# A choice of experts is split over two rounds: its first group of heads in the seventh, its other three in the eighth

## The diff under test

The constant PACE goes. The dense work of a stage is first listed in pieces with their units, so that the total is counted. The list is cut after the last part of the coming choice's first group. What stands ahead of the cut is woven into the first seven rounds; the rest (the three other groups of that choice) is woven into the eighth, which had only experts. The very first choice is cut in the same way: its rest leads the first stage, as it did.

```diff
-PACE = (296.0, 216.3, 243.3)
...
-    def together(until, total, *slow):
-        first, spent = at[0], 0.0
-        for gen in slow:
+    def pieces(*gens):
+
+        n, found = len(steps), []
+        for gen in gens:
             for units in gen:
-                spent += units or 1.0
-                upto(min(until, first + int((until - first) * spent / total)))
+                found.append((steps[n:], units or 1.0))
+                del steps[n:]
+            found.append((steps[n:], 0.0))
+            del steps[n:]
+        return found
+
+    def chosen_first(dense, t, l):
+
+        n = next(n for n, (part, _) in enumerate(dense) if ("pick", t, l, 0, 6) in part)
+        return dense[:n + 1], dense[n + 1:]
+
+    def together(until, dense):
+        first, spent, total = at[0], 0.0, sum(units for _, units in dense)
+        for part, units in dense:
+            steps.extend(part)
+            spent += units
+            upto(min(until, first + int((until - first) * spent / total)))
         upto(until)
...
-    c00 = choose(0, 0)
-    while ("pick", 0, 0, 0, 6) not in steps:
-        next(c00)
-    together(16 + 32 * 7, PACE[0], c00, hybrid(1), choose(1, 0))
-    upto(16 + 32 * 8)
-    together(16 + 32 * 15, PACE[1], mla(0), choose(0, 1))
-    upto(16 + 32 * 16)
-    together(16 + 32 * 23, PACE[2], mla(1), choose(1, 1))
-    upto(16 + 32 * 24)
+    now, later = chosen_first(pieces(choose(0, 0)), 0, 0)
+    for part, _ in now:
+        steps.extend(part)
+    for r, gens, t, l in ((7, (hybrid(1), choose(1, 0)), 1, 0), (15, (mla(0), choose(0, 1)), 0, 1),
+                          (23, (mla(1), choose(1, 1)), 1, 1)):
+        now, rest = chosen_first(pieces(*gens), t, l)
+        together(16 + 32 * r, (later + now) if r == 7 else now)
+        together(16 + 32 * (r + 1), rest)
```

## What the kernel has to compute

```python
def peer_ffn(h, w_q, sub_keys, u_tab, v_tab):
    ...
        q = (xc @ w_q).reshape(t, PEER_HEADS, 2, PEER_QDIM // 2)
        sc = jnp.einsum('thpc,hpnc->thpn', q, sub_keys).astype(jnp.float32)
        v_half, i_half = lax.top_k(sc, PEER_TOPK_HALF)
        cand = (v_half[:, :, 0, :, None] + v_half[:, :, 1, None, :]).reshape(t, PEER_HEADS, -1)
        cand_idx = (i_half[:, :, 0, :, None] * PEER_NKEYS + i_half[:, :, 1, None, :]).reshape(t, PEER_HEADS, -1)
        top_s, pos = lax.top_k(cand, PEER_TOPK)
        expert = jnp.take_along_axis(cand_idx, pos, axis=-1)
        g = jax.nn.softmax(top_s, axis=-1)
        u = u_tab[expert]
        act = jax.nn.gelu(jnp.einsum('thkd,td->thk', u, xc).astype(jnp.float32), approximate=False)
        w = (g * act).astype(xc.dtype)
        return jnp.einsum('thk,thkd->td', w, v_tab[expert])
...
    for i in range(DEPTH_2):
        h = rms_norm_2(x, attn_norm[i])
        j = i // 2
        if i % 2 == 0:
            x = x + even_mixer(h, cos64, sin64, hyb_w_in[j], hyb_w_out[j])
        else:
            x = x + mla_mixer(h, cos32, sin32, mla_w_in[j], mla_q_norm[j], mla_kv_norm[j],
                              mla_w_uq[j], mla_w_ukv[j], mla_w_out[j])
        h = rms_norm_2(x, ffn_norm[i])
        x = x + peer_ffn(h, peer_w_q[i], peer_sub_keys[i], peer_u[i], peer_v[i])
```

## The kernel as it stood

| | before |
|---|---|
| time, median of 3 runs | 2250.2 us (2249.06 to 2270.14) |
| the profiled execution's own time | 2253.09 us |
| its span | 2251.2 us |
| busy: TensorE, VectorE, GpSimd, ScalarE | 81%, 53%, 50%, 19% |
| time of the gathers' packets, share of 16 DMA engines | 62.7% |
| time of the other loads' packets, the same | 23.2% |
| HBM traffic | 321 GB/s over the span |

### Profiler output for the unedited kernel

One profiled execution on the slowest core, in us unless ns is written; L12 is line 12 of the kernel. 1 busy time (PEld: TensorE's weight loads), 2 busy tenths in 40 slices (PEclk: granted clock), 3 DMA queues, 4 the chain that ended last, 5 costly groups with the idle time before them and its releaser, 6 DMA issues.

```text
span 2251.2 us, 16914 instructions
## 1 busy us (share of the span) xinstructions
PE 1831.2 (81%) x5186; PEld 913.8 (41%) x5186; DVE 1199.2 (53%) x3112; ACT 431.3 (19%) x1050; POOL 1118.1 (50%) x1028
## 2 busy tenths in 40 slices
PE   3997999998389888985897888779879886677777
PEld 1465886455134334432343433334444332222223
DVE  6654431142895554785435468743454886444442
ACT  1022000112021222211222222111322211211111
POOL 0000000000566466675647667775576677777774
PEclk9967999987689999998899999999999999999999
DMA  9841665283799989997999999999999999999996
GB/s 349 305 158 57 206 200 183 81 279 131 276 354 354 393 313 348 402 381 271 360 373 375 360 403 402 360 349 370 388 344 378 382 355 365 354 388 409 410 409 269
DMA packets 255015, 722.94 MB, mean 321 GB/s; under 512 B 24559, under 2 KB 49743, under 8 KB 254287
## 3 DMA queue, kind: packets, MB, share of 16 engines
q0 software_dynamic: 147456, 536.94, 62.7%
q1 hardware_dynamic: 107470, 184.93, 23.2%
HBM read 720.74 MB, written 1.05 MB: 321 GB/s over the span
## 4 chain that ended last, share of the span: by engine, by line
PE 56%; DMA 17%; DVE 10%; POOL 7%; issue 5%; ACT 5%; SPq 1%; DVEq 0%; ACTq 0%
PE PS L549 16%; DMA gring<-in_peer_v_dram,sel_idx 14%; PE PS L729 12%; PE PS L730 11%; POOL gring L1527 7%; PE PS L661 7%; PE PS L492 3%; PE PS L634 2%; PE PS L598 2%; DVE gring L1386 2%; DMA gring<-in_peer_u_dram,sel_idx 2%; ACT diags L961 1%; PE PS L615 1%; DVE work L1194 1%; ACT work L918 1%
## 5 line engine op out<-in xcount | busy, mean ns | idle before, releaser
L1527 POOL DMA_INDIRECT gring<-in_peer_u_dram,sel_idx x512 | 565.3, 1104 | 790.2 <-DVE sel_g L1379 577.2
L1386 DVE CUSTOM_DVE_ANT_0 gring<-gring,hs 128x1024 f32<-128x1024 f32 x512 | 617.5, 1222 | 368.6 <-DMA gring<-in_peer_u_dram,sel_idx 367.8
L729 PE MATMUL PS<-gring,diags 128*128 128x512 f32 x1024 | 561.6, 631 | 307.9 <-ACT diags L961 165.2
L1527 POOL DMA_INDIRECT gring<-in_peer_v_dram,sel_idx x512 | 552.7, 1079 | 317.3 <-PE PS L730 222.6
L730 PE MATMUL PS<-gring,diags 128*128 128x512 f32 x1024 | 538.2, 608 | 0.0
L549 PE MATMUL PS<-wring,hTs 128*128 128x512 f32 (+3 forms) x968 | 411.5, 574 | 10.9 <-DMA wring<-in_hyb_w_in_dram 4.2
L729 PEld LDWEIGHTS PS<-gring,diags 128*128 128x128 f32 x1024 | 176.5, 194 | 599.7 <-ACT diags L961 318.3
L730 PEld LDWEIGHTS PS<-gring,diags 128*128 128x128 f32 x1024 | 199.8, 195 | 254.7 <-issue 254.7
L961 ACT ACTIVATE diags<-consts,acts 128x128 f32<-128x128 f32 x512 | 185.7, 395 | 466.7 <-PE PS L730 444.5
L549 PEld LDWEIGHTS PS<-wring,hTs 128*128 128x128 f32 x968 | 180.6, 196 | 220.5 <-issue 219.4
L661 PE MATMUL PS<-hTs,wring 128*128 128x256 f32 (+1 forms) x768 | 155.4, 366 | 1.9 <-DVE hTs L989 1.9
(11 more groups left out here) (177 smaller groups left out, 1103.6 us busy)
## 6 DMA issues: line engine op xcount, KB each, us to landing
wring<-in_peer_w_q_dram SPq DMA_DIRECT2D x32, 1024.0 KB, 13.1
wring<-in_w_ada_dram SPq DMA_DIRECT2D x24, 1024.0 KB, 9.9
wring<-in_w_up_dram SPq DMA_DIRECT2D x44, 512.0 KB, 5.1
wring<-in_hyb_w_in_dram SPq DMA_DIRECT2D x20, 1024.0 KB, 8.4
wring<-in_w_in_dram SPq DMA_DIRECT2D x10, 1024.0 KB, 8.3
wring<-in_w_down_dram SPq DMA_DIRECT2D x10, 1024.0 KB, 5.1
wring<-in_hyb_w_out_dram SPq DMA_DIRECT2D x8, 1024.0 KB, 17.1
gring<-in_peer_u_dram,sel_idx POOLq DMA_INDIRECT x512, 7.3
```

Source lines behind the costliest of these rows:

```text
L729: pe.e.matmul(ybank[0], d, row[i % NG][:, 0:512], start=first, stop=last)
L1386: e.tensor_tensor_reduce(row[i % NG], row[i % NG], h[t], 1.0, 0.0, ALU.mult, ALU.add, acts[:, c:c + 1]).then_inc(dotted, 1)
L1527: gp.e.indirect_dma_start(out=row[i % NG], out_offset=None, in_=table, in_offset=bass.IndirectOffsetOnAxis(ap=sel_idx[:, c:c + 1], axis=0) ...
```

## Forecast, written ahead of the run

The prediction took transfers to bound the kernel nearly everywhere: 27 us lost in the eighth rounds, against 16 us from the first stage's hole and 24 us from the seven rounds, a gain of 13 us to 2237 us, range 2208 to 2262.

## Timing with the edit

The edit cost 0.72% of the run time.

| | before | after |
|---|---|---|
| time, median of 18 runs each | 2252.7 us (2243.8 to 2270.1) | 2267.8 us (2258.6 to 2279.3) |
| ratio to before, 95% interval | | 1.0072 [1.0050, 1.0093] |
| the profiled execution's own time | 2253.1 us | 2259.4 us |
| its span | 2251.2 us | 2257.4 us |

The kernel is 0.7% slower, some 15 us, and above the forecast range. The profiled execution of after is one of its shortest, so the two traces show 6 of the 15 us.

What follows compares the result with a forecast made beforehand.

Steps and rivals of the forecast that it cites:

- The price of the eighth round: Eighth round of each stage: 16 dots (21 us) and three groups (42 us) need 63 us of VectorE, some 66 with waits.
- its transfers: Eighth round: gathers take 41 us and 6.3 MB more of weights 16 us, 57 us together.
- an excess of 9 us over the transfers: Eighth round: some 66 us where the transfers need 57, about 9 us lost in each of three stages, 27 us.
- The return of the seven rounds: First seven rounds: without the three groups, more gathers beside each other piece give back some 8 us a stage, 24 us.
- half of the gap: First seven rounds: perhaps half of the 3% to 5% by which their DMA share lies under 1.02 closes.
- The hole in the first stage: End of first stage: one group's choice runs after the last paired expert, at low DMA share; some 16 us given back.
- a limit by the transfers: Where the change acts: transfers bound the kernel nearly everywhere; stretches with dense work stand at DMA shares of 0.97 to 1.02.
- The way to the other side: Eighth round takes 80 us, seven rounds return only 16 us of weights: about 2275 us; slower by over 1% had 0.15.

## Review

### Why the prediction was wrong

The kernel's gathers run in rounds, and eight rounds are called a stage here; the change acts in three stages. The main cause of the slower time: with three of a choice's four groups woven in, each eighth round is limited by VectorE. It is busy 64 to 65 of 68 us there, the round took 43 before, and the seven rounds ahead give back less than that: 75.8 us are lost and 61.4 us won in the profiled executions. With only two groups moved, the eighth round takes 50 us and the kernel 0.9958 [0.9928, 0.9988] of the time before, against 1.0072 [1.0050, 1.0093] with three. Doubling a piece of the choice's VectorE work, 12.4 us in each eighth round, lengthened it from 68.7 to 81.9 us, so in that round's length VectorE's work is paid in full.

**The price of the eighth round was right, its transfers only by luck.** The forecast set 63 us of VectorE work and 66 us for the round; measured were 64 to 65 and 68. It counted an excess of 9 us over the transfers, 57 us with 6.3 MB of the three groups' weights. Those weights did not come: in the second stage the round moved 2.2 MB of the next layer's weights, and 20.3 MB of gathers where it had 15.8. At the 408 GB/s of gathers alone that is an estimated 55 us, near the forecast for another reason. With 11 us of VectorE's work left out, the round took 60 to 64 us at a DMA share of 0.91 to 0.95, which points to the transfers as the next limit, close behind.

**The return of the seven rounds is the step that failed.** The forecast said that they lose the three groups' weights, 16 us of transfers, and that with more gathers beside each other piece they close half of the gap between their DMA share and 1.02, some 8 us a stage: 24 us, and 40 in the first stage with its hole. The weights stayed: all eight loads of w_q, the choice's projection weights, were still issued in the seven rounds. And the gap didn't close: the share was 0.99 and 0.98 in the second and third stage before and 0.98 in both after. What left the seven rounds was less: in the second stage their transfers fell from 143.4 to 136.7 MB, at 378 and 376 GB/s, and 4.5 of the 6.7 MB are gathers that were only put off to the eighth round. The return was 23, 15 and 24 us, 61 for a forecast of 88. A part of the gap is new: the gathers now wait 8 to 10 us for the first group's choice at the end of the seven rounds, and the share falls to 0.46 and 0.41 for some 10 us in the second and third stage, with 0.99 ahead of that, and to 0.68 for 12.6 us in the first; before, the second stage had 0.97 there. What is left of the gap, and what the wait alone is worth, no run here shows.

**The hole in the first stage was mis-sized.** The forecast gave it 16 us, since a group's choice ran there with no expert beside it. With nothing but the count made exact (312.5 units, which the forecast had as 312.6, for 296) the kernel before took 0.9961 [0.9926, 0.9995] of its time, some 9 us less. The first stage, from the first choice to its sum, fell by 7 us. What took back the rest stays open.

**The seven rounds are not bound by the transfers alone.** The forecast read shares of 0.97 to 1.02 as a limit by the transfers, and gave the VectorE work that leaves them no worth of its own. The same doubling in the kernel before, where those groups lie in the seven rounds, cost 0.8%: 17 us (11 to 24 by the interval) for 37 us of added work. VectorE's work there costs about half its length.

**The way to the other side was named, with another mechanism.** The forecast's slower case was a round of 80 us, by picks, dots and turns that wait for each other, and 2275 us. The round took 68, with VectorE idle for some 4 us of it. The time rose because the seven rounds returned less than forecast. The new wait of the gathers looked like such a case; with the first group chosen 12 gathers earlier the wait was gone, the round still took 66.6 us, and the kernel stood at 1.0106 [1.0074, 1.0138]. With two groups moved the wait was gone too, so the gain of that kernel may hold a part of the wait's price; but the round's fall from 66.6 to 50.4 us, between two kernels that both lack the wait, is not the wait's.

The Trainium skill, "Perfetto Trace Analysis", section "Optimization Strategy", says that a kernel with several regimes may gain by interleaving them. With two groups the trace agrees only so far that nothing was lost against an exact count (0.9958 and 0.9961); with three it does not: VectorE's work in the round then grows from 49 to 65 us, past the 55 us that its transfers are estimated to take in the second stage.

### What to carry to other kernels

Before work is woven into a gap, add up each engine's time there: the eighth round had 23 us of VectorE's time free, two groups of 14 us nearly fit, and the third had to be paid for. Read from the program which loads move with the work: a load that is issued ahead stays where it was. What a stretch gives back for work that leaves it is not what an engine did for that work; read it from an experiment that adds or removes a known amount, since a DMA share near 1 does not say that the rest is free. Where an old constant and a new order change together, run the constant by itself: here the exact count alone was the gain of 0.4%, which the new order then spent.

### What was not expected of the hardware

VectorE's work beside gathers that keep the DMA engines 95 to 99% busy still costs about half its length: 37 us more of it cost 17 us in the kernel before. And with two groups woven in, the eighth round took 50.4 us, less than the 52 us that its gathers and the weights of two groups were taken to need. The profile shows why: in the second stage 16.2 MB of gathers and 0.13 MB of other loads were moved in it, and none of those weights.
